# A decoder layer with mixture of experts: eight sums over partitions moved from TensorE to GpSimd

**Profiler page.** How to read it: one execution, slowest core, us unless ns; L and a number is a source line. 1 busy time by engine, 2 the same in 40 slices (tenths; PEclk the granted TensorE clock), 3 DMA queues, 4 the chain that set the end, 5 groups by cost and what they waited for, 6 DMA issues and landing times.

```text
span 771.2 us, 12454 instructions
## 1 busy us (share of the span) xinstructions
PE 733.9 (95%) x5030; PEld 386.1 (50%) x5030; DVE 326.9 (42%) x811; ACT 174.1 (23%) x349; POOL 9.5 (1%) x22
## 2 busy tenths in 40 slices
PE   4999999999999999999999999999999998899895
PEld 1588888888886444333343333334333343233332
DVE  1108693854556486323334333331323333323334
ACT  3213330200000332222222222221212222212223
POOL 0200001000000000000000000000000000000000
PEclk9999999999999999999999999999999999999998
DMA  9999726786959588999999999999999999999991
GB/s 337 379 351 365 222 99 208 257 284 207 315 189 420 220 325 297 378 422 421 417 376 421 422 421 420 415 420 413 421 421 421 417 417 421 421 422 419 421 391 70
DMA packets 76165, 271.46 MB, mean 352 GB/s; under 512 B 4728, under 2 KB 33536, under 8 KB 53456
## 3 DMA queue, kind: packets, MB, share of 16 engines
q1 hardware_dynamic: 74544, 264.78, 87.9%
q0 software_dynamic: 1264, 5.79, 2.0%
q10 hardware_dynamic: 304, 0.13, 0.1%
HBM read 269.62 MB, written 1.05 MB: 351 GB/s over the span
## 4 chain that ended last, share of the span: by engine, by line
PE 74%; DMA 19%; SPq 3%; DVE 2%; ACT 1%; issue 1%; POOLq 0%; ACTq 0%; DVEq 0%
PE bank L1150 72%; DMA ring<-exp_w_dram 16%; DMA ring<-w_in_dram 2%; SPq L369 2%; PE bank L1521 1%; SPq L372 1%; DMA reg<-reg 1%; DVE bank L1104 0%; PE bank L1239 0%; DVE reg L987 0%; POOLq L115 0%; ACT L621 0%; ACT h_hT L646 0%; ACT reg L533 0%; DVE y_part L1108 0%
## 5 line engine op out<-in xcount | busy, mean ns | idle before, releaser
L1150 PE MATMUL bank<-ring,h_hT 128*32 128x512 f32 (+2 forms) x2112 | 261.1, 586 | 13.0 <-DMA ring<-exp_w_dram 13.0
L1150 PEld LDWEIGHTS bank<-ring,h_hT 128*32 128x32 f32 (+1 forms) x2112 | 80.6, 113 | 153.5 <-issue 132.2
L1150 PE MATMUL bank<-h_hT,ring 128*128 128x256 f32 x704 | 155.6, 380 | 1.1 <-DMA ring<-w_in_dram 1.1
L1150 PEld LDWEIGHTS bank<-h_hT,ring 128*128 128x128 f32 x704 | 133.3, 190 | 20.3 <-ACT h_hT L505 1.4
L1150 PE MATMUL bank<-ring,const_misc 128*32 128x512 f32 x1008 | 116.5, 595 | 0.7
L1104 DVE TENSOR_TENSOR bank<-bank,reg 128x512 f32<-128x512 f32 x64 | 44.5, 695 | 54.6 <-PE bank L1150 54.6
L1108 DVE TENSOR_TENSOR y_part<-bank,y_part 128x512 fp32r<-128x512 f32 x64 | 44.3, 692 | 42.4 <-ACT y_part L672 21.2
L1150 PEld LDWEIGHTS bank<-ring,const_misc 128*32 128x32 f32 x1008 | 30.3, 109 | 62.3 <-issue 57.6
L661 ACT ACTIVATE reg<-bank 128x256 f32<-128x256 f32 x32 | 12.3, 384 | 205.6 <-PE bank L1150 205.6
L1087 DVE TENSOR_TENSOR reg<-reg,bank 128x256 f32<-128x256 f32 x32 | 13.5, 422 | 102.2 <-ACT reg L661 102.2
L1150 PEld LDWEIGHTS bank<-take,h_part 128*128 128x128 f32 x288 | 38.9, 190 | 28.6 <-issue 27.6
(11 more groups left out here) (236 smaller groups left out, 462.7 us busy)
## 6 DMA issues: line engine op xcount, KB each, us to landing
ring<-exp_w_dram SPq DMA_DIRECT2D x171, 1024.0 KB, 14.6
ring<-ada_w_dram SPq DMA_DIRECT2D x24, 1024.0 KB, 12.8
ring<-w_in_dram SPq DMA_DIRECT2D x24, 1024.0 KB, 12.4
ring<-exp_w_dram SPq DMA_DIRECT2D x35, 512.0 KB, 13.5
ring<-w_branch_dram SPq DMA_DIRECT2D x4, 1024.0 KB, 12.8
ring<-w_out_dram SPq DMA_DIRECT2D x4, 1024.0 KB, 8.7
ring<-shared_w_dram SPq DMA_DIRECT2D x2, 1024.0 KB, 15.1
spare<-exp_w_dram SPq DMA_DIRECT2D x2, 1024.0 KB, 14.6
```

What stands on the lines that cost most here:

```text
L1150: return pe.matmul(o, lhsT, rhs, start=start, stop=stop, skip_group_check=True)
```

**Starting point.**

| stretch, us | PE | DVE | ACT | GpSimd | clock | DMA | GB/s |
|---|---|---|---|---|---|---|---|
| 140 to 160 | 20.00 | 17.84 | 2.42 | 0.00 | 1.00 | 0.61 | 189 |
| 160 to 180 | 20.00 | 10.87 | 1.19 | 0.00 | 1.00 | 1.07 | 363 |
| 180 to 200 | 20.00 | 9.63 | 1.55 | 0.00 | 1.00 | 0.56 | 162 |
| 200 to 220 | 20.00 | 8.93 | 1.44 | 0.00 | 1.00 | 1.08 | 366 |
| 220 to 240 | 20.00 | 9.63 | 1.19 | 0.00 | 1.00 | 0.58 | 221 |
| 240 to 260 | 20.00 | 14.62 | 0.96 | 0.00 | 1.00 | 1.01 | 419 |
| 260 to 280 | 19.68 | 12.18 | 9.29 | 0.00 | 1.00 | 0.35 | 136 |
| 280 to 771 | 467.18 | 178.60 | 117.33 | 1.26 | 0.99 | 0.97 | 397 |

**Reference program.**

```python
mod = (c_act @ ada_w[l] + ada_b[l]).reshape(B, N_MOD, D_MODEL)     # 1024 x 6144
shift_m, scale_m, gate_m = mod[:, 0, None], mod[:, 1, None], mod[:, 2, None]
shift_f, scale_f, gate_f = mod[:, 3, None], mod[:, 4, None], mod[:, 5, None]
h = rms_norm(x, mix_norm_g[l]) * (1.0 + scale_m) + shift_m
mix = mixer_sublayer(h, ...)            # four mixers, 16 gate units, output projection
x = x + gate_m * mix
h = rms_norm(x, ffn_norm_g[l]) * (1.0 + scale_f) + shift_f
x = x + gate_f * moe_ffn(h, ...)        # router, 64 experts of 256, top 6, shared expert
```

**Patch.**

`cast` moves from TensorE's program to GpSimd's. In place of a product of a 128 x 128 matrix of ones with `part2` into a PSUM bank, GpSimd runs its operation across partitions from `part2` into one new SBUF tile `cond`. As there is one such tile, each sum now waits for `cast_out` of the one before (`cast_read` at m; before, at min(m, 6)). DVE waits for the eighth sum before it begins to route, and TensorE no longer waits for `cast_read` in the expert loop. GpSimd has started its bias loads ahead of the first sum.

```diff
+        cond = sb("cond", [P, 512])
-        B_CAST = [3, 3, 3, 3, 3, 3, 3, 2]
@@ GpSimd
+            def cast(m):
+                pool.wait_ge(S["acc_done"], 2 * m + 2)
+                if m:
+                    pool.wait_ge(S["cast_read"], m)
+                pool.partition_all_reduce(cond[:, :], part2[:, m % 2, :], P, bass.bass_isa.ReduceOp.add).then_inc(S["cast_done"], 1)
+            for m in range(8):
+                cast(m)
             pool.wait_ge(S["final_in"], 16)
@@ VectorE, cast_out
-                ins = dve.tensor_tensor(dst, bank[B_CAST[m]][:, :], dst, ALU.add)
+                ins = dve.tensor_tensor(dst, cond[:, :], dst, ALU.add)
@@ VectorE, ahead of the routing
             dve.wait_ge(S["late_in"], 32)
+            dve.wait_ge(S["cast_done"], 8)
             route(0)
@@ TensorE
-            def cast(m):
-                pe.wait_ge(S["acc_done"], 2 * m + 2)
-                if m:
-                    pe.wait_ge(S["cast_read"], min(m, 6))
-                mm(bank[B_CAST[m]][:, :], cn("ones", 0, P), part2[:, m % 2, :]).then_inc(S["cast_done"], 1)
...
-                if g % 2 and g >= 5:
-                    cast((g - 5) // 2)
...
-            cast(6)
...
-            cast(7)
...
-                    if opening:
-                        pe.wait_ge(S["cast_read"], 8)
```

**Estimate beforehand.** TensorE was taken to bound the kernel where the sums stand; 7 x 0.85 = 6.0 us leave its path, about 5 reach the end, and 773.65 - 5 = 769 us. Range 766 to 830 us.

**After the run.** Run time stayed within half a per cent, down by 0.4%.

The changed kernel takes 769.86 us in the median of six runs (769.22 to 771.32), the kernel before 772.91 us in six runs. The ratio is 0.996 with a 95% interval of 0.995 to 0.997: 3 us faster, and the forecast was 769, 5 us faster. Measured once more in eleven runs it took 771.13 us against 773.05 us, ratio 0.9972 (0.9963 to 0.9981), 2 us faster. Seven sums of 0.86 us each, 6.0 us in all, left TensorE's unbroken stream, so about half of it or more was lost somewhere.

What follows compares the result with a forecast made beforehand.

Steps and rivals of the forecast that it cites:

- Seven of the eight products lie on the path, the eighth does not: TensorE's stream: seven sums of 0.85 us leave the path, 6.0 us; the eighth, after the output projection, precedes a wait.
- The gain reaches the end because the weights' loads follow TensorE's chain: Expert loads, paused from 260 to 280 us, wait for TensorE to return slots; about 5 of 6 us reach the end.
- GpSimd's time for one sum, taken as 4 to 9 us: GpSimd's sum over partitions: no row had it; floor 1.26 us from an elementwise product; 4 to 9 us likeliest.
- the loop of sum, read, accumulation and merge: Gate stage: sum time plus 5.6 us against 17.4 us for two gates; past 12 us, last five or six add excess.
- The strong rival: GpSimd works column by column, 20 us per sum: mixing ends 12 us later, loops add 40, about 820 us; slower 0.42 overall.
- Up to 8 us nothing is lost: Sum 6 stalls VectorE by its time less 2.8 us; waits before residual and transposes absorb 5.3 us; break-even near 13.
- half idle: VectorE's load from 140 to 260 us, while TensorE is busy 20 of every 20 us.

**Why the prediction was right, and which step missed.**

The time was forecast at 769 us and came out at 769.86 us, with the direction right. The number came closer than the gain: forecast were 5 us, measured 3.05 and, the second time, 1.9. That is in part luck. The forecast started from three runs of the kernel before at 773.65 us, where larger sets gave 772.9 to 773.2, and a cost that it did not have was smaller than the gain. The main cause of the faster kernel is what was forecast: TensorE bounds the gate stage, and seven products with ones, each 0.86 us from start to start, leave its stream. With no sum on either engine the stage is 5.17 us shorter, and the whole kernel takes 768.24 us against 773.2 us. What kept the changed kernel at 2 to 3 us instead of 5 is that GpSimd's first sum held up VectorE, for 2.0 us, just where TensorE was about to wait for it, and that in some executions TensorE's clock then fell.

- *Seven of the eight products lie on the path, the eighth does not: right.* 7 x 0.86 = 6.0 us. With GpSimd's first sum made to start about 4 us later, past the critical chain, the stage from the gate ahead of the third branch product to the output projection shrank by 5.27 us, and the missing 0.7 us is a wait that appears as TensorE, without the product, comes to that branch product before VectorE is ready: the room there was 0.19 us, less than the 0.86 us of a product. Removing the eighth product left the stretch from the output projection to the experts at 51.2 us.
- *The gain reaches the end because the weights' loads follow TensorE's chain: right.* The loads that pause during the output projection go on 28.56 us after its start both before (at 272.88 us) and after (at 271.03 us). The part from the first expert product to the end is 475.0 to 476.3 us in all profiles, with no trend.
- *GpSimd's time for one sum, taken as 4 to 9 us: a little high.* It is 3.2 to 3.6 us, which lies far under the 12 us at which the loop of sum, read, accumulation and merge would have set the pace. (Two gates were taken as 17.4 us; in the traces they are 17.3 us without a product with ones between them and 18.1 us with one.) The strong rival, an operation that works column by column at 20 us, fell.
- *Up to 8 us nothing is lost: this step failed.* It counted GpSimd's time only as latency between two waits and took VectorE's own work as unchanged, calling VectorE half idle from 140 to 260 us. In the first 20 us of that, where the first sum falls, it was busy for 17.84 us. And GpSimd's sum holds VectorE. The first one, from 141.69 to 145.19 us, caught a VectorE operation of 0.41 us and stretched it to 2.21, and the next of its kind from 0.41 to 0.64, in the convolution's normalization, on a chain that had 0.19 us of room before TensorE would wait for it. TensorE started the third branch product 2.68 us late, of which 0.67 remain when the first sum comes later. That one hold costs 2.0 us, and the same GpSimd operation added to the unchanged kernel shows it by itself: 775.02 us against 773.2, and 1.90 us more in that stage, as the room took the rest. The five later sums of the gate stage, some 17 us apart, held accumulations that nobody waits for, and the last two held a merge and a residual that had room; with all eight sums on GpSimd and only the first one later the stage was as short as with no sum on either engine (100.89 and 100.99 us).
- *The clock of TensorE was left out.* In one profile of the changed kernel, after the 2.5 us wait, the granted clock was 0.57 between 148 and 152 us (0.50 from 149 to 151 us, the lower of its two levels, 1.2 GHz of 2.4), which cost 1.7 us; in a second profile with the same wait it stayed at 1.00. With useless products in the wait it stayed at 1.00, and that kernel took 769.0 to 770.1 us in every run. That the changed kernel's two groups of times (769 to 770, and 771 to 772 us) are executions without and with that fall fits in size and in their mean clocks, but only the two profiled ones show it. A fall between 32 and 36 us, in work that is the same in all the kernels run, made the profiles of the kernel with the first sum later and of the one without sums reach the gate stage some 1.8 us late, and some of the slower executions may have had that one. The Trainium skill, TensorE: Matmul & The Clock Gate, section "What's actually happening", says that hardware gates this clock by how busy TensorE has lately been; the falls told here agree in kind, as each came behind a wait of TensorE of 1.6 to 2.5 us. Waits of 1.60, 1.67 and, once, 2.52 us were followed by none.

So the account closes: 6.0 saved, 0.7 for arriving early, 2.0 for the hold, and 1.7 in those executions in which the clock falls: that leaves 3.3 us without the fall and 1.6 us with it. The first medians differ by 3.05 us, the second by 1.9.

**What to carry to other kernels.**

A sum over partitions moved to GpSimd was not free for VectorE: look at what VectorE has to do in the first two microseconds after such a sum starts, and at who waits for that. Other GpSimd operations were not tried here. Where a result has slack, as here 15 us, let the operation start behind VectorE's critical chain and not as soon as its input is there; one such wait was worth 2 us and, where the clock would have fallen, 3.7. And before taking a product from an engine that never idles, look how near its neighbours are to being waited for: here it was 0.19 us. A mean such as "half idle" over 120 us hides that.

**What the runs showed of the hardware.**

GpSimd's sum holds VectorE mainly in its first part, and not every operation. The TENSOR_SCALAR of 128 x 256 caught at 142.12 us needs 0.41 us by itself and ended at 144.33, so it was let go at about 143.9, 2.2 us after the sum began and 1.3 us before the sum's recorded end. For those at 241.93 and 253.83 (0.69 us by themselves) the same reckoning gives 2.1 us. One that reads a PSUM bank, at 253.11 us, lay inside a sum, in that first part, and took its usual 0.69 us. In the gate stage four accumulations took 4.97 us instead of 3.11, all of the 1.86 us in the one that started 0.5 us into the sum (2.61 us instead of 0.74), which puts the release 2.4 us after the sum's start. Inside the first sum's later part a TENSOR_TENSOR with two SBUF inputs (144.25 us) took its usual 0.41 us, but the TENSOR_SCALAR at 144.70 took 0.64 in place of 0.41; why that one lost 0.23 us more stays open.

The Trainium skill, SBUF — State Buffer, section "SBUF: two separate sides", states that VectorE and GpSimd share a pair of ports as an exclusive lock: a GpSimd operation, or a VectorE operation in a 2-port mode or with two SBUF inputs, whichever starts first, has it for the whole instruction, and the other waits. The trace agrees with the lock and with the freedom of the PSUM reader; with "for the whole instruction" it does not, as VectorE was let go 2.1 to 2.4 us into sums of 3.2 to 3.6 us recorded. The measurement decides here, with the reserve that recorded lengths on GpSimd are rough.
